# Issuing the first two row gathers of the expert stage inside the routing stage

## What was changed

The two buffers `X` and their semaphores are made before the routing stage, ahead of its own tiles. VectorE signals when `token` is written; GpSimd, which had no program in the routing stage, waits for that signal there and issues the gathers of tiles 0 and 1. In the expert stage these two issues are gone; the others are as before.

```diff
--- before.py
+++ after.py
@@ -217,8 +217,10 @@
 
         K["into"], K["share"], K["last_into"] = K["knorm"][:, 0:SLOTS].bitcast(I32), K["combine"][:, 0:SLOTS], K["combine"][:, SLOTS:SLOTS + 4].bitcast(I32)
         sb.free((SMALL, AT_SLOTS))
+        K["X"], K["x_in"] = [sb(f"X{b}", D) for b in range(2)], [sem(f"expert_x_in{b}") for b in range(2)]
+        free = sb.gaps[0][0]
         phase_route(nc, A, K, sb, psum)
-        sb.free((SMALL, AT_SLOTS))
+        sb.free((free, AT_SLOTS))
         phase_experts(nc, A, K, out, sb, psum)
 
 
@@ -2090,6 +2092,12 @@
                     dve.tensor_copy(K["logit"][:ROWS[j], j, :], psum[:ROWS[j], 6, 0:20]).then_inc(r_done, 1)
 
 
+def gather_rows(pool, K, j):
+
+    pool.indirect_dma_start(out=K["X"][j % 2], out_offset=None, in_=K["hn_dram"],
+                            in_offset=bass.IndirectOffsetOnAxis(ap=K["token"][:, j:j + 1], axis=0)).then_inc(K["x_in"][j % 2], 16)
+
+
 def phase_route(nc, A, K, sb, psum):
 
 
@@ -2099,6 +2107,7 @@
         sem = lambda n: nc.alloc_semaphore(name="route_" + n)
         c_in, exp_in, exp_out, counted, prefixed, placed, table_made = (sem(n) for n in (
             "c_in", "exp_in", "exp_out", "counted", "prefixed", "placed", "table_made"))
+        token_made = sem("token_made")
         bias, consts, strict, ones, tok, valid, emask = sb("bias", 20), sb("consts", 53), sb("strict", P), sb("ones", P), sb("tok", NT), sb("valid", NT), sb("emask", E, NT)
         gm, eg, gs = sb("gm", NT), sb("eg", NT, G), sb("gs", NT)
         ohg, es16, es, e2 = sb("ohg", NT, G), sb("es16", NT, 16), sb("es", NT, PE_), sb("e2", NT, PE_)
@@ -2132,6 +2141,12 @@
             act.wait_ge(exp_in, 2)
             act.activation(tm, tm, ACT.Exp).then_inc(exp_out, 1)
 
+        @block.gpsimd
+        def _(pool):
+            pool.wait_ge(token_made, 1)
+            for j in range(2):
+                gather_rows(pool, K, j)
+
         @block.tensor
         def _(pe):
             pe.wait_ge(counted, 1)
@@ -2277,7 +2292,7 @@
             dve.tensor_copy(K["share"], psum[:, 2, SLOTS:2 * SLOTS])
             dve.tensor_scalar(empty, found, 0.0, dummy, ALU.is_equal, ALU.mult)
             D_()
-            dve.tensor_copy(K["token"], named)
+            dve.tensor_copy(K["token"], named).then_inc(token_made, 1)
             dve.scalar_tensor_tensor(empty, empty, -1.0, found, ALU.add, ALU.add)
             D_()
             dve.tensor_copy(K["into"], empty)
@@ -2312,11 +2327,11 @@
         st.enter_context(nc.cleanup_on_exit())
         sem = lambda n: nc.alloc_semaphore(name="experts_" + n)
         pair = lambda n: [sem(n + "0"), sem(n + "1")]
-        x_in, y_out = pair("x_in"), pair("y_out")
+        x_in, y_out = K["x_in"], pair("y_out")
         gu_split, wd_ready, into_copied = sem("gu_split"), sem("wd_ready"), sem("into_copied")
         turned, x_placed, x_split, gu_done, activated, h_done, h_turned, h_placed, y_made, y_done = (
             sem(n) for n in ("turned", "x_placed", "x_split", "gu_done", "activated", "h_done", "h_turned", "h_placed", "y_made", "y_done"))
-        X, XT, HT = [sb("X", D) for _ in range(2)], [sb.halves("XT", KC, P) for _ in range(2)], [sb("hT", 2, P) for _ in range(2)]
+        X, XT, HT = K["X"], [sb.halves("XT", KC, P) for _ in range(2)], [sb("hT", 2, P) for _ in range(2)]
         hg, up, Y = [sb("hg", FF) for _ in range(2)], [sb("up", FF) for _ in range(2)], [sb("Y", D) for _ in range(2)]
         block = st.enter_context(nc.Block())
         PAIRS = SLOTS // 2
@@ -2360,10 +2375,6 @@
 
         @block.gpsimd
         def _(pool):
-            def gather(j, par):
-                pool.indirect_dma_start(out=X[par], out_offset=None, in_=K["hn_dram"],
-                                        in_offset=bass.IndirectOffsetOnAxis(ap=K["token"][:, j:j + 1], axis=0)).then_inc(x_in[par], 16)
-
             def add(par, into):
                 pool.indirect_dma_start(out=out["y_all"], out_offset=bass.IndirectOffsetOnAxis(ap=into, axis=0),
                                         in_=Y[par], in_offset=None, compute_op=ALU.add).then_inc(y_out[par], 16)
@@ -2387,17 +2398,15 @@
                 hidden(j, j % 2)
                 if ahead:
                     pool.wait_ge(turned, j + 2)
-                    gather(j + 3, (j + 1) % 2)
+                    gather_rows(pool, K, j + 3)
                 if j:
                     store(j - 1)
                 rest_of_rows(j + 2, j % 2)
 
             last = last_pair(pool)
-            for j in range(2):
-                gather(j, j)
             rest_of_rows(0, 0)
             pool.wait_ge(turned, 1)
-            gather(2, 0)
+            gather_rows(pool, K, 2)
             rest_of_rows(1, 1)
             tile(0)
             for i in range(2, FEWEST // 2):
```

## The program it belongs to

```python
def hier_moe(x, w_rg, b_rg, w_re, b_re, w_gate, w_up, w_down):
    g_logits = x @ w_rg + b_rg                       # 4 groups, the best one is taken
    g_idx = argmax(g_logits)
    e_logits = (x @ w_re + b_re)[group g_idx]        # 4 experts in the group
    top_p, top_i = lax.top_k(softmax(e_logits), 2)   # the best two are taken
    gate = p_g * top_p / sum(top_p)
    combine = sum(one_hot(g_idx * 4 + top_i, 16) * gate)
    h = silu(einsum('btd,edf->btef', x, w_gate)) * einsum('btd,edf->btef', x, w_up)
    return einsum('btef,efd->btd', h * combine, w_down)
```

## Baseline

| what | value |
|---|---|
| time, median of 3 runs | 1706.21 us (1703.58 to 1713.49) |
| profiled execution, its own time | 1712.46 us |
| profiled execution, span | 1710.8 us |
| TensorE busy | 1469.6 us (86%) |
| VectorE busy | 734.9 us (43%) |
| ScalarE busy | 585.5 us (34%) |
| GpSimd busy | 429.0 us (25%) |
| moved by DMA, mean | 192.76 MB, 113 GB/s |

### Its profile

How to read it: one execution, slowest core, us unless ns; L and a number is a source line. 1 busy time by engine, 2 the same in 40 slices (tenths; PEclk the granted TensorE clock), 3 DMA queues, 4 the chain that set the end, 5 groups by cost and what they waited for, 6 DMA issues and landing times. The chain is left out here.

```text
span 1710.8 us, 27220 instructions
## 1 busy us (share of the span) xinstructions
PE 1469.6 (86%) x9559; PEld 1165.0 (68%) x9560; DVE 734.9 (43%) x1514; ACT 585.5 (34%) x1312; POOL 429.0 (25%) x562
## 2 busy tenths in 40 slices
PE   5999899976888888876777999999898829999996
PEld 3555565555878787864456999999677726666663
DVE  4544775574665656453222322121323263433340
ACT  2433343343555545452223211111322203333332
POOL 1000110112333333322320000000000006677772
PEclk8999999988899999997888999999999858999999
DMA  7001300031010200305855212212365425999993
GB/s 235 1 1 62 96 28 14 16 100 49 9 57 7 69 9 29 108 31 205 320 181 181 68 51 60 82 55 83 112 200 172 140 75 146 331 275 263 279 258 49
DMA packets 155620, 192.76 MB, mean 113 GB/s; under 512 B 13607, under 2 KB 125742, under 8 KB 155502
## 3 DMA queue, kind: packets, MB, share of 16 engines
q1 hardware_dynamic: 142894, 147.16, 26.5%
q0 software_dynamic: 12608, 44.05, 9.7%
HBM read 152.18 MB, written 39.79 MB: 112 GB/s over the span
## 5 line engine op out<-in xcount | busy, mean ns | idle before, releaser
L1806 PE MATMUL psum<-x_hi,Wg_hi 128*128 128x368 f32 x384 | 127.4, 332 | 8.9 <-DVE Wg_lo L1866 8.9
L543 PE MATMUL psum<-Wr,xT 128*128 128x512 f32 (+1 forms) x288 | 127.5, 596 | 0.0
L538 PE MATMUL psum<-xT,Wr 128*128 128x368 f32 x384 | 124.9, 480 | 3.0 <-PEq L243 3.0
L1807 PE MATMUL psum<-x_lo,Wg_hi 128*128 128x368 f32 x384 | 127.5, 332 | 0.0
L1808 PE MATMUL psum<-x_hi,Wg_lo 128*128 128x368 f32 x384 | 127.0, 331 | 0.0
L1063 PE MATMUL psum<-Wa_hi,x_hi 128*128 128x384 f32 (+1 forms) x288 | 106.8, 371 | 20.3 <-DVE Wa_lo L1311 9.8
L1890 DVE TENSOR_TENSOR g<-g,psum 128x368 f32<-128x368 f32 x48 | 23.6, 534 | 205.4 <-PE psum L1820 205.4
L538 PEld LDWEIGHTS psum<-xT,Wr 128*128 128x128 f32 x384 | 72.9, 193 | 48.5 <-issue 9.0
L1064 PE MATMUL psum<-Wa_lo,x_hi 128*128 128x384 f32 (+1 forms) x288 | 102.8, 357 | 0.0
L1065 PE MATMUL psum<-Wa_hi,x_lo 128*128 128x384 f32 (+1 forms) x288 | 102.5, 356 | 0.0
L2304 DVE CAST W_hi<-W_raw 128x2048 fp32r<-128x2048 f32 x30 | 41.7, 1390 | 141.3 <-PE psum L2467 111.7
(11 more groups left out here) (373 smaller groups left out, 3610.4 us busy)
## 6 DMA issues: line engine op xcount, KB each, us to landing
Kp<-cache_k SPq DMA_DIRECT2D x64, 256.0 KB, 4.9
Vp<-cache_v POOLq DMA_DIRECT2D x64, 256.0 KB, 5.0
Wd<-w_down SPq DMA_DIRECT2D x16, 1024.0 KB, 7.1
W_raw<-w_gate SPq DMA_DIRECT2D x15, 1024.0 KB, 12.0
W_raw<-w_up SPq DMA_DIRECT2D x15, 1024.0 KB, 15.1
Wr<-w_in SPq DMA_DIRECT2D x8, 1024.0 KB, 7.8
Wg<-w_in SPq DMA_DIRECT2D x16, 512.0 KB, 4.8
Wa<-w_in SPq DMA_DIRECT2D x12, 512.0 KB, 5.8
```

What stands on the lines that cost most here:

```text
L538: mm = pe.matmul(bank[:, 0:CH], Wb[0][:, k, c0:c0 + P], K["xT"][:, k, CH * i:CH * i + CH], start=(k == 0), stop=(k == KC - 1))
L543: mm = pe.matmul(bank[:ROWS[i], :], K["xT"][:, k, cols(i)], Wb[1][:, k, :], start=(k == 0), stop=(k == KC - 1))
L1806: pe.matmul(banks[j], wh[:, k, half(j)], xh[:, k, chunk(n)], start=(k == 0), stop=False)
L1807: pe.matmul(banks[j], wh[:, k, half(j)], xl[:, k, chunk(n)], start=False, stop=False)
```

## Timing with the edit

The edit hardly moved the run time (+0.31%).

The changed kernel takes 1713.55 us (median of 20 runs, 1706.39 to 1718.12) against 1707.79 us for the kernel before (20 runs, 1701.15 to 1713.49). The ratio is 1.0031, 95% interval 1.0020 to 1.0042: slower by about 5.3 us (3.4 to 7.2 by the interval). The forecast had been 1704.2 us, from the 1706.21 us of the first three runs.

A forecast was written before the change was run, and what follows sets the result against it. A chain of short steps at the seam bounds the kernel: gathers issued 2.2 us earlier, seam left about 2.4 us later, TensorE starting near 1408.0 to 1408.5 instead of 1410.41, 2.0 us saved in sum, so 1704.2 us, range 1699 to 1710.

The forecast's parts named there:

- The bound: Routing-to-expert seam: only a chain of short steps bounds the kernel; first transposes wait 7.40 us for the first gather.
- The step that failed: The routing stage ends when GpSimd has issued both gathers, about 1406.5 us, so the seam is left about 2.4 us later.
- The second term: VectorE's split of expert 1 starts some 2.4 us later, costing nothing, since the next split waits 21.42 us for TensorE.
- The named way to a slower kernel: At the seam, waiting for gathers to land or a repeated weight wait like 12.28 us gives about 1717 us; slower 0.04.
- the 12.28 us named with it: A wait for an expert's weights, 12.28 us, of a kind that the delayed weight load might repeat.

## Review

### Why the prediction was wrong

**The cause.** The forecast was 1704.2 us, 2.0 us under the 1706.21 us of the first three runs; the change made the kernel slower by 5.3 us (ratio 1.0031, 1.0020 to 1.0042). What failed lies at the seam, the passage from the routing stage to the expert stage. The two gathers that were moved into the routing stage make GpSimd the last engine at that stage's end: its drain there takes 7.11 us and ends 0.4 us behind the gathers' last packet, and every engine waits for it at the barrier. With the drain taken out (and the stage's semaphores not cleared) and all else of the change kept, the ratio to the kernel before was 0.9985 (0.9966 to 1.0005) and the first gate product came 6.1 us earlier than in the changed kernel. With two gathers in the routing stage whose rows nobody reads, and the two used ones issued in the expert stage as before, it was 1.0033 (1.0016 to 1.0051).

**The bound.** The prediction said that a chain of short steps bounds the seam, and that the first transposes waited for the first gather. That held: with the drain out, they waited for its landing again and came 1.9 us earlier than before, close to the 2.0 us forecast. The whole time of that kernel, 0.9985 (0.9966 to 1.0005), does not show a gain by itself.

**The step that failed.** The prediction let the routing stage end when GpSimd had issued the second gather, estimated by the issue records (1.11 and 2.17 us), and so let VectorE start 2.4 us later than before. It started 6.8 us later, 8.06 us behind the start of the CAST that writes the table, against 1.27. The estimate of the issues' end was close (2.9 us behind that CAST forecast, 2.8 measured: records of 1.11 and 0.96 us, done at 1403.20). What failed is that the stage does not end there: the packets ran to 1407.29, and the drain, for which the stage's end waits, ended at 1407.69. The Trainium skill's page "Perfetto Trace Analysis", section "DMA Instruction — SWDGE (GPSIMD)", says that the record of such a DMA ends when the last descriptor is written, not when the data have moved; the trace agrees, with packets until 4.1 us past the end of the second record. So TensorE's transposes came 2.6 us later than before, though their rows were there.

**The second term.** The prediction held that a later split of expert 1's weights costs nothing, since the next split waits 21 us for TensorE. That looks only at who needs the split's result, not at whom the split meets. Before, it ended at 1411.95 and GpSimd's first low part ran from 1414.44, alone, in 2.34 us. After, VectorE's W_lo subtraction ran from 1413.24 to 1415.53, the low part was issued at 1413.79 and ended at 1417.74: 3.95 us, on the chain to the first gate product, 2.21 us of them behind the subtraction's end. That is 1.6 us more than alone, and it went when the split was made to wait for the low part (2.34 us again, first gate product 1.6 us earlier). The Trainium skill's page "SBUF — State Buffer", section "Who interferes with whom", says that a VectorE instruction with two SBUF inputs contends with a GpSimd instruction that reads SBUF; the trace agrees, since both read two tiles in SBUF and the one issued later ended 2.21 us behind the other, close to the 2.34 us that it takes alone.

**The sum as measured.** At the first gate product: 2.6 us from the drain and 1.6 us from the meeting, 4.2 us in all, inside the 3.4 to 7.2 us of the timed runs. The meeting is itself a consequence of the late stage's end: without the drain the low part was back at 2.34 us. From there to the end the six profiled executions took 290.8 to 293.8 us, in no order that follows the change, so the 1.1 us between 4.2 and 5.3 can't be given to anything.

**The named way to a slower kernel** was half right: "the seam also waits for the gathers to land" is what happened. Its price, 1717 us, is some 11 us over those 1706.21, about that of one more wait for weights like the 12.28 us named with it. No such wait came. TensorE waited twice for split weights behind the seam, before and after, and not longer:

```profile
PE psum L2465 <- DVE W_lo L2306: 7.2, 2, 3.8
...
PE psum L2474 <- DVE W_lo L2321: 6.3, 2, 3.3
```

The first line is of the kernel before, the second of the changed one: us in total, times, longest. With expert 3's load made 10 us later still, the ratio was 1.0020 (1.0003 to 1.0036). That the time stayed within 0.5%, to which the prediction gave a chance of 0.92, is owed to the small size of the seam and not to the mechanism that it forecast.

### What to carry to other kernels

A DMA issued ahead of a stage's end is not free of that stage: where GpSimd, which issued the gathers, drained at the end, all engines waited until 0.4 us behind their last packet. Such a move should pay where the stage ends later than the transfer anyway, or ends without the drain; here only the second was tried, and the gain of 1.9 us at the first gate product rests on its trace. When the engine that ends a stage changes, price the new last arrival by what its drain waits for, not by its busy records. And for each instruction that the move makes later, look also at what it will then run beside.

### What the runs showed of the hardware

GpSimd's drain took 7.11 us with two gathers of 128 rows of 4 KB outstanding and 4.76 us with one; at the later drain of the same stage's end, with none outstanding, 0.08 us. Its record starts 0.25 us ahead of the first issue's, so its length holds the issues too. It ended 0.3 to 0.4 us behind the last packet in all four kernels that kept it. Whether it waits for the data, or for something of GpSimd's own that ends with them, stays open: no run holds the packets back alone. The timeline does not name it: behind VectorE's 7.53 us of idle time it puts TensorE's sequencer (PEq L2105).

The meeting of GpSimd and VectorE goes both ways. With the split made to wait, the second low part took 4.30 us beside VectorE's subtraction, and the CAST behind that, 1.22 us when alone, took 3.40 us: it started at 1419.49, and the low part beside it ended at 1421.81.
